# Output projections in pieces of two row blocks, with two raw copies

**Profiler page.** The page is one execution under the profiler, slowest core; times in us unless marked ns, Lnnn a source line. Parts: engine busy times, 40 slices in busy tenths (PEclk is TensorE's granted clock), DMA queues, the critical chain, the costliest instruction groups (busy, mean ns, idle before and its releaser), DMA issues. The chain is left out here.

```text
span 3427.1 us, 43820 instructions
## 1 busy us (share of the span) xinstructions
PE 2993.3 (87%) x14952; PEld 2290.1 (67%) x14952; DVE 2187.0 (64%) x2532; ACT 1639.2 (48%) x1917; POOL 889.6 (26%) x737
## 2 busy tenths in 40 slices
PE   6999999989978869999999956868878799999991
PEld 2986969869656548777777744324455587777771
DVE  3553644536332669888988867332236798888896
ACT  2222222222121238877878746123322688778881
POOL 0000000000000013566555530023200335666650
PEclk7999999999989789999999988879987899999996
DMA  5441522414051339999999966100023699999995
GB/s 180 133 124 53 152 80 89 129 47 143 25 203 59 116 143 377 388 368 381 390 383 382 387 255 242 52 5 0 0 72 148 252 388 354 366 375 371 353 349 234
DMA packets 200085, 732.49 MB, mean 214 GB/s; under 512 B 34700, under 2 KB 81078, under 8 KB 140838
## 3 DMA queue, kind: packets, MB, share of 16 engines
q1 hardware_dynamic: 142712, 633.64, 50.1%
q0 software_dynamic: 44016, 88.98, 6.8%
q10 hardware_dynamic: 13248, 8.39, 0.8%
HBM read 708.77 MB, written 89.21 MB: 233 GB/s over the span
## 5 line engine op out<-in xcount | busy, mean ns | idle before, releaser
L1488 DVE TENSOR_TENSOR gu_lo<-raw_gu,gu_hi 128x2048 fp32r<-128x2048 f32 x288 | 659.7, 2292 | 120.9 <-ACT gu_hi L1430 119.0
L1430 ACT ACTIVATE gu_hi<-raw_gu 128x2048 fp32r<-128x2048 f32 x288 | 551.6, 1917 | 236.9 <-DMA raw_gu<-in_exp_w_gu 214.9
L80 PE MATMUL bank<-gu_hi,xT_hi 128*128 128x512 f32 x1152 | 469.7, 408 | 6.6 <-DVE gu_lo L1488 6.5
L80 PE MATMUL bank<-w_hi,hT_hi 128*128 128x256 f32 x1536 | 444.5, 289 | 17.1 <-issue 9.8
L81 PE MATMUL bank<-gu_lo,xT_hi 128*128 128x512 f32 x1152 | 456.5, 396 | 0.0
L82 PE MATMUL bank<-gu_hi,xT_lo 128*128 128x512 f32 x1152 | 456.3, 396 | 0.0
L82 PE MATMUL bank<-w_hi,hT_lo 128*128 128x256 f32 x1536 | 438.3, 285 | 0.0
L81 PE MATMUL bank<-w_lo,hT_hi 128*128 128x256 f32 x1536 | 435.8, 284 | 0.0
L1331 POOL DMA_INDIRECT rows<-h,from_row x144 | 334.3, 2322 | 122.8 <-POOL from_row L1328 121.9
L1492 DVE TENSOR_TENSOR down_lo<-raw_down,down_hi 128x2048 fp32r<-128x2048 f32 x144 | 330.2, 2293 | 37.0 <-ACT down_hi L1434 24.2
L1343 POOL DMA_INDIRECT y<-y,to_row x144 | 192.1, 1334 | 553.7 <-ACT y L1454 530.1
(11 more groups left out here) (331 smaller groups left out, 4840.2 us busy)
## 6 DMA issues: line engine op xcount, KB each, us to landing
raw_gu<-in_exp_w_gu SPq DMA_DIRECT2D x288, 1024.0 KB, 15.4
raw_down<-in_exp_w_down SPq DMA_DIRECT2D x144, 1024.0 KB, 15.0
ada<-in_ada_w SPq DMA_DIRECT2D x80, 512.0 KB, 3.7
picked<-y SPq DMA_DIRECT2D x20, 2048.0 KB, 14.2
w<-in_ret_w_in SPq DMA_DIRECT2D x32, 1024.0 KB, 5.9
ada<-in_ada_w SPq DMA_DIRECT2D x4, 2048.0 KB, 18.1
raw_wo<-in_ret_w_o SPq DMA_DIRECT2D x8, 1024.0 KB, 5.0
oT<-oT ACTq DMA_DIRECT2D x24, 256.0 KB, 2.6
```

The costliest lines, as they stand in the source:

```text
L80: pe.matmul(out, hi, w_hi, start=first, stop=False)
L1430: act.activation(gu_hi[:, j, s * HK:(s + 1) * HK], raw_gu[:, j, s], ACT.Copy).then_inc(gu_hi_ready[s], 1)
L1488: dve.tensor_tensor(gu_lo[:, j, at], raw_gu[:, j, s], gu_hi[:, j, at].bitcast(F32), ALU.subtract).then_inc(gu_ready[s], 1)
```

**Timings so far.**

| what | value |
| --- | --- |
| time before, median of 3 (lowest to highest) | 3421.33 us (3412.57 to 3430.79) |
| the profiled execution: its time, its span | 3428.8 us, 3427.1 us |
| PE, DVE and ACT busy over the span | 87%, 64%, 48% |
| projection after retention: first load issued, last addition to x ends | 951.95 us, 1102.21 us |
| projection after attention: first load issued, last addition to x ends | 2505.77 us, 2564.91 us |
| PE busy from 975 to 1100 us, granted clock | 125.0 of 125.0 us, 1.00 |
| granted clock from 950 to 975 us | 0.55 |
| retention: raw weights 1 MB, raw o 1.5 MB, issue to landing (medians) | 5.0 us, 7.7 us |

**Task.**

```python
def readout(y_f, y_b, g_f, g_b):
    o = jax.nn.silu(g_f) * rms_scale(y_f).reshape(b, L, RET_VW) + jax.nn.silu(g_b) * rms_scale(y_b).reshape(b, L, RET_VW)
    return o @ w_o
...
o = o.transpose(1, 0, 2, 3, 4).reshape(b, S, MLA_HEADS * MLA_V)
out_lat = o @ w_o
...
x = x + g_ml * out_l
    ctx = ctx + g_mc * out_c
```

**Change tried.** A piece is two row blocks instead of four, so there are 8 and 4 pieces in each half. The raw weights and the raw o have two copies of half the size, each with its own semaphore, and a load waits for the split of the piece before the last. The split weights keep two slots, of half the size. The order of the matmuls is the same. The gate and x are loaded ahead of the last piece of the first half, as before.

```diff
-    KP = 4
+    KP = 2
     pieces = kt // KP
...
-        raw_w = k.sb(ctx, "raw_wo", [P, KP, NC])
-        raw_o = k.sb(ctx, "raw_oT", [P, KP, n * P]) if oT is None else None
+        raw_w = k.sb(ctx, "raw_wo", [P, 2, KP, NC])
+        raw_o = k.sb(ctx, "raw_oT", [P, 2, KP, n * P]) if oT is None else None
...
-        w_in, o_in = k.sem("wo_in"), k.sem("oT_in")
+        w_in, o_in = [k.sem("wo_in0"), k.sem("wo_in1")], [k.sem("oT_in0"), k.sem("oT_in1")]
...
-                    if m:
-                        sp.wait_ge(w_ready, m)
-                    sp.dma_start(raw_w[:], w.rearrange("(k p) n -> p k n", p=P)[:, q * KP:(q + 1) * KP, j * NC:(j + 1) * NC]).then_inc(w_in, 16)
+                    if m >= 2:
+                        sp.wait_ge(w_ready, m - 1)
+                    sp.dma_start(raw_w[:, m % 2], w.rearrange("(k p) n -> p k n", p=P)[:, q * KP:(q + 1) * KP, j * NC:(j + 1) * NC]).then_inc(w_in[m % 2], 16)
                     if j == 0 and oT is None:
-                        if q:
-                            sp.wait_ge(o_split, q)
-                        sp.dma_start(raw_o[:], oT_dram[q]).then_inc(o_in, 16)
+                        if q >= 2:
+                            sp.wait_ge(o_split, q - 1)
+                        sp.dma_start(raw_o[:, q % 2], oT_dram[q // 2][:, (q % 2) * KP:(q % 2 + 1) * KP]).then_inc(o_in[q % 2], 16)
...
-                act.wait_ge(w_in, 16 * (m + 1))
+                act.wait_ge(w_in[m % 2], 16 * (m // 2 + 1))
...
-                act.activation(w_hi[:, m % 2], raw_w[:], ACT.Copy).then_inc(w_hi_ready, 1)
+                act.activation(w_hi[:, m % 2], raw_w[:, m % 2], ACT.Copy).then_inc(w_hi_ready, 1)
...
-                        act.wait_ge(o_in, 16 * (m + 1))
+                        act.wait_ge(o_in[m % 2], 16 * (m // 2 + 1))
...
-                dve.tensor_tensor(w_lo[:, m % 2], raw_w[:], w_hi[:, m % 2].bitcast(F32), ALU.subtract).then_inc(w_ready, 1)
+                dve.tensor_tensor(w_lo[:, m % 2], raw_w[:, m % 2], w_hi[:, m % 2].bitcast(F32), ALU.subtract).then_inc(w_ready, 1)
```

More of the change, by code:

```diff
@@ L819, in o_piece @@
         def o_piece(q):
-            return raw_o[:] if oT is None else oT[:, q * KP:(q + 1) * KP]
+            return raw_o[:, q % 2] if oT is None else oT[:, q * KP:(q + 1) * KP]
         @block.sync
```

**Predicted.** TensorE never waits once a projection has started, so only each opening stands in series with the stage before. Gains of 6 us after retention and 4 after attention, 10 us off 3421, give 3411 us, between 3401 and 3422.

**After the run.** New time over old: 0.9963, so close to no change.

| | before | after |
| --- | --- | --- |
| median | 3422.65 us | 3409.91 us |
| lowest to highest, 20 runs each | 3411.76 to 3430.79 us | 3399.21 to 3424.37 us |
| ratio, 95% interval | | 0.9963 (0.9951 to 0.9975) |
| profiled execution: time, span | 3428.8, 3427.1 us | 3405.68, 3403.9 us |

The kernel is 12.7 us faster (0.37%). Multiplied with 3422.65 us, the interval of the ratio is 8.6 to 16.8 us.

The account below looks back on a forecast made before the run.

Parts of the forecast that it names:

- The gain at the opening after retention: Opening of the projection after retention: first matmul at about 961.5 us instead of 967.53, a gain of 6 us.
- The gain after attention: Opening after attention: load perhaps 1.2 us sooner, roundings and last subtraction 3 us shorter, a gain of about 4 us.
- Refills that stay hidden: Slot refills behind matmuls: about 4.1 us behind 8.2, after attention 3.3 behind 5.4, so TensorE should not wait.
- The last piece of the first half: After retention: its loads, behind 4 MB of gate and x, land near 1010 us, before their slot frees at about 1013.
- The turn and the tail: Turn of the halves: VectorE's 1.33 us per tile against TensorE's 1.36 keeps the next subtraction in time; end tail unchanged.
- The way to the other side: Strongest counter-case, at the refills: halved refills do not fit, 1 us of stall at each of some 20 turns, 3431 us.

**Why the prediction was right.**

It forecast 3411 us, 10 us less, and the kernel took 3409.91 us, 12.7 us less with an interval of 8.6 to 16.8. That the time was met to 1 us is partly luck, as the interval is some 4 us to either side and the time before came out at 3422.65 us and not 3421; what the traces bear out is the gain of 10 us and where it lies. The forecast called this gain about what the runs of before differ by, but its three runs lay 18 us apart.

**The cause of the outcome.** TensorE has no gap once it has started a projection, and each projection is fenced off from the stages around it, so the loading and splitting of the first piece is bare time. With half the piece the first matmul comes 9.8 instead of 15.6 us after the first load after retention, and 7.0 instead of 11.6 us after attention; the two projections get shorter by 6.5 and 4.1 us, 10.5 us in all. With the change in the projection after retention alone the kernel took 3414.96 us and the other projection stayed at 59.2 us (59.1 before). With the first matmul made to wait for two pieces, and nothing else altered, the two projections got 4.5 us longer again, and the median went back from 3409.91 to 3414.19 us, a step that the medians alone would not set clear of the noise.

**The gain at the opening after retention, said to be 6 us.** It was 5.8: 2.9 us from the loads (landed and taken up 6.4 us after the first issue, against 9.3), 1.3 from the rounding of o and 1.6 from its subtraction. Loads do not halve with their size: 1 MB of weights landed 5.0 us after its issue, 0.5 MB after 3.4 and 0.25 MB after 2.6 (medians of the stage). The Trainium skill, in "DMA: Bandwidth & Descriptors" under the anatomy of one DMA, puts a fixed part of about 2.0 us on each transfer on GpSimd's path; these transfers were issued by SyncE, and their last step, 0.8 us less for 0.25 MB less, leaves 1.8 us that do not scale, close to that figure.

**The gain after attention, said to be 4 us.** The opening shrank by 4.6 us: 3.0 from the roundings and the subtraction, as said, and 1.6 from the load, for which 1.2 were put down. The projection shrank by 4.1 only, as the slow clock (granted 0.50) lasted 6.0 us from the first matmul instead of 5.0.

**Refills that stay hidden, 4.1 us behind 8.2 and 3.3 behind 5.4.** They took 4.2 behind 8.2 and 3.4 behind 5.4, and TensorE waited for none.

**The last piece of the first half, whose loads were to land near 1010 us, 3 us before the slot comes free at about 1013.** The weights landed at 1008.7 us and o at 1010.6 (issued at 999.16, 11.5 us on the way), and the slot came free at 1011.23, so TensorE did not wait, but the margin was 0.6 us for o and not 3. The term that was mis-sized is the time in the queue behind gates and x: counted from the first load of the stage (951.95 us in the forecast, 950.39 in the run) the slot came free when it was said, after 61 us, and the last load landed after 60.2 us and not after 58. The forecast also took too narrow a mark. A piece that is split later than its slot comes free still has the 8.2 us of the piece before it to hide behind: here the split was over at 1015.46 us and TensorE needed it at about 1019.1, so the loads had more than 5 us to spare. That this was the thin place was shown by one raw copy in place of two: o landed 67.1 us after the first load of the stage, TensorE stood still for 1.95 us, and the projection took 147.3 us instead of 143.8. With one copy, and gates and x loaded in portions over the pieces, it was 143.8 us again.

**The turn and the tail.** VectorE adds a tile in 1.33 us and TensorE finishes one in 1.36, which was said to bring the next subtraction in time and to leave the tail unchanged. At the turn after retention the subtraction ended at 1030.80 us, 4.6 us before TensorE needed it, and the tail stayed at 1.45 us. With pieces of one block TensorE finishes one in 0.68 us; the tail grew to 4.7 us, the last piece waited 5.67 us for its loads, and the kernel took 3423.99 us, no better than before, although its openings were shorter still.

**The way to the other side, stalls of 1 us at each of some 20 turns.** None came with two blocks, where a refill takes half of the time that it has. Of the two reasons given for such stalls, fixed costs of each wait and a last piece delayed by x, only the second ever showed after retention, as one gap with a single raw copy (1.95 us) and with pieces of one block (5.67 us), and not as a stall at each turn.

**What to carry to other kernels.**

Where a stage stands between barriers and its main engine never waits once it runs, only the first piece counts: make it small, and leave the rest large enough that a refill, the drain at the end and any burst of other loads in the same queue still fit behind one piece. A second raw copy is worth what its earlier issue shields from such a burst (3.5 us here, by the traces), and in the one trace with the burst spread out a single copy did as well. Judge a gain of 0.3% by the stage in the trace and by medians of many runs, not by two spans: two traces with equal projections differed by 9 us elsewhere, and the median of twenty runs still left some 4 us to either side.

**What the runs showed of the hardware.**

With one raw copy, a gap of 1.95 us between matmuls was followed by a fall of the granted clock from 1.00 to 0.50. It fell only about a microsecond after TensorE had begun to work again, and stayed low for 3.4 us; gap and slow clock together cost 3.8 us. With pieces of one block, a gap of 1.98 us in the projection after attention cost its own length alone: the granted clock stayed at 1.00. So a gap of 2 us may or may not cost the clock as well, and the length of the gap does not say which; why it fell in one case and not in the other stays open.

The two levels are 1.2 and 2.4 GHz. Each projection begins at the lower one: after retention the granted clock was 0.50 for 5.1 us from the first matmul before the change and for 3.6 us with it, and then 1.00. The Trainium skill says in "TensorE: Matmul & The Clock Gate", Part 1, that the throttled state is the default and activity releases it; these rows agree. How long the slow clock lasts was not the same from case to case: in the projection after attention it was 5.0 us before and 6.0 us with the change. So an opening that is shortened gives back up to 1 us more or less than itself.
